# Spreading the PSUM banks of a Mamba-2 (SSD) pass: step sizes, gated output and output projection move to other banks

## The diff under test

The banks of three things move. The step sizes and their cumulative sums (24 columns) leave ps3 for columns 256 to 279 of ps6, whose columns 0 to 255 hold the scores C B^T. The transposes of the gated output leave ps2 for ps3. The output projection's two halves leave ps0 and ps1 for ps7 and ps0; ps7 also holds the diagonal part of y, ps0 also the part from the state. XO is 0, so the convolution stays in ps0 and ps1. Not shown: an assertion in `emit` that the order obeys the dependences, and the import of os with a switch that is off by default, which change nothing in the program that is built.

```diff
@@ -690,22 +698,22 @@
         P.op("act", I.copy(out=tm[:, sub, :], in_=psb[2][:, 0:768]), r=["ps2"], w=["tm%d" % sub])
         TM = ["tm%d" % sub]
         for k in range(8):
-            P.op("pe", I.matmul(ps[3][:, 0:8], lhsT=xT5[:, k, c0:c1], rhs=win[:, k, 2560:2568], start=(k == 0), stop=(k == 7)),
-                 r=XT + [WIN[k]], w=["ps3"])
-        P.op("dve", I.tensor_tensor(out=sm[:, 0:8], in0=ps[3][:, 0:8], in1=dtb[:], op=ALU.add), r=["ps3", "dtb"], w=["sm_%d" % bi])
+            P.op("pe", I.matmul(ps[6][:, 256:264], lhsT=xT5[:, k, c0:c1], rhs=win[:, k, 2560:2568], start=(k == 0), stop=(k == 7)),
+                 r=XT + [WIN[k]], w=["ps6"])
+        P.op("dve", I.tensor_tensor(out=sm[:, 0:8], in0=ps[6][:, 256:264], in1=dtb[:], op=ALU.add), r=["ps6", "dtb"], w=["sm_%d" % bi])
         P.op("act", I.activation(out=sm[:, 8:16], in_=sm[:, 0:8], func=AF.Exp), r=["sm_%d" % bi], w=["sm_%d" % bi])
         P.op("act", I.activation(out=dtt[:], in_=sm[:, 8:16], func=AF.Ln, bias=oneb[:, 0:1]), r=["sm_%d" % bi, "oneb"], w=["dtt_%d" % bi])
         P.op("dve", I.tensor_tensor(out=aa[:], in0=dtt[:], in1=aneg[:], op=ALU.mult), r=["dtt_%d" % bi, "aneg"], w=["aa_%d" % bi])
-        P.op("pe", I.matmul(ps[3][:, 8:16], lhsT=CFs(tri_n), rhs=aa[:], start=True, stop=True), r=["aa_%d" % bi, "cf"], w=["ps3"])
-        P.op("pe", I.matmul(ps[3][:, 16:24], lhsT=CFs(ones_n), rhs=aa[:], start=True, stop=True), r=["aa_%d" % bi, "cf"], w=["ps3"])
-        P.op("dve", I.tensor_scalar(out=sm[:, 16:24], in0=ps[3][:, 8:16], scalar1=-1.0, scalar2=None, op0=ALU.mult),
-             r=["ps3"], w=["sm_%d" % bi])
-        P.op("act", I.activation(out=sm[:, 24:32], in_=ps[3][:, 8:16], func=AF.Exp), r=["ps3"], w=["sm_%d" % bi])
-        P.op("dve", I.tensor_tensor(out=sm[:, 32:40], in0=ps[3][:, 16:24], in1=sm[:, 16:24], op=ALU.add),
-             r=["ps3", "sm_%d" % bi], w=["sm_%d" % bi])
+        P.op("pe", I.matmul(ps[6][:, 264:272], lhsT=CFs(tri_n), rhs=aa[:], start=True, stop=True), r=["aa_%d" % bi, "cf"], w=["ps6"])
+        P.op("pe", I.matmul(ps[6][:, 272:280], lhsT=CFs(ones_n), rhs=aa[:], start=True, stop=True), r=["aa_%d" % bi, "cf"], w=["ps6"])
+        P.op("dve", I.tensor_scalar(out=sm[:, 16:24], in0=ps[6][:, 264:272], scalar1=-1.0, scalar2=None, op0=ALU.mult),
+             r=["ps6"], w=["sm_%d" % bi])
+        P.op("act", I.activation(out=sm[:, 24:32], in_=ps[6][:, 264:272], func=AF.Exp), r=["ps6"], w=["sm_%d" % bi])
+        P.op("dve", I.tensor_tensor(out=sm[:, 32:40], in0=ps[6][:, 272:280], in1=sm[:, 16:24], op=ALU.add),
+             r=["ps6", "sm_%d" % bi], w=["sm_%d" % bi])
         P.op("act", I.activation(out=sm[:, 40:48], in_=sm[:, 32:40], func=AF.Exp), r=["sm_%d" % bi], w=["sm_%d" % bi])
         P.op("dve", I.tensor_tensor(out=sm[:, 48:56], in0=sm[:, 40:48], in1=dtt[:], op=ALU.mult), r=["sm_%d" % bi, "dtt_%d" % bi], w=["sm_%d" % bi])
-        P.op("act", I.activation(out=sm[:, 56:64], in_=ps[3][:, 16:24], func=AF.Exp), r=["ps3"], w=["sm_%d" % bi])
+        P.op("act", I.activation(out=sm[:, 56:64], in_=ps[6][:, 272:280], func=AF.Exp), r=["ps6"], w=["sm_%d" % bi])
         o_t, _w = CF[tri_n]
         tri_b = bass.AP(cf.tensor, cf.offset + o_t, [list(cf.ap[0]), [0, 8], [1, 128]])
         P.op("dve", I.tensor_tensor(out=abc[:], in0=tri_b, in1=bc8(aa, 128), op=ALU.mult), r=["aa_%d" % bi, "cf"], w=["abc_%d" % bi])
@@ -788,24 +796,26 @@
             P.op("dve", I.scalar_tensor_tensor(out=ygn[:, g * 256:(g + 1) * 256], in0=y0[:, g * 256:(g + 1) * 256],
                                                scalar=ss2[:, 4 + g:5 + g], in1=ssn[:, g * 256:(g + 1) * 256],
                                                op0=ALU.mult, op1=ALU.mult), r=["y0_%d" % bi, "ss2_%d" % bi, "ssn"], w=["ygn_%d" % bi])
+        YB = 3
         for k in range(4):
-            P.op("pe", I.transpose(out=psb[2][:, k * 128:(k + 1) * 128], in_=ygn[:, k * 128:(k + 1) * 128], identity=CBs("ident")),
-                 r=["ygn_%d" % bi, "cb"], w=["ps2"])
+            P.op("pe", I.transpose(out=psb[YB][:, k * 128:(k + 1) * 128], in_=ygn[:, k * 128:(k + 1) * 128], identity=CBs("ident")),
+                 r=["ygn_%d" % bi, "cb"], w=["ps%d" % YB])
         sl = sub % 2
         hs_ = 0
         mixS = A["mixS"][sl]
-        P.op("act", I.copy(out=mixS[:], in_=psb[2][:, 0:512].rearrange("p (k t) -> p k t", k=4)),
-             r=["ps2"], w=["mixS%d" % sl])
+        P.op("act", I.copy(out=mixS[:], in_=psb[YB][:, 0:512].rearrange("p (k t) -> p k t", k=4)),
+             r=["ps%d" % YB], w=["mixS%d" % sl])
         P.dma("sp", xres[sl][:], xsrc_rows, w=["xres"])
         for half in range(2):
+            ob = (7, 0)[half]
             for k in range(8):
                 lh = mixT[:, k, tokrow0:tokrow0 + 128] if k < 4 else mixS[:, k - 4, :]
-                P.op("pe", I.matmul(ps[half][:, 0:512], lhsT=lh,
+                P.op("pe", I.matmul(ps[ob][:, 0:512], lhsT=lh,
                                     rhs=wout[:, k, half * 512:(half + 1) * 512], start=(k == 0), stop=(k == 7)),
-                     r=["mixA", "mixS%d" % sl, WOUT[k]], w=["ps%d" % half])
-            P.op("dve", I.tensor_tensor(out=hout[hs_][:, half * 512:(half + 1) * 512], in0=ps[half][:, 0:512],
+                     r=["mixA", "mixS%d" % sl, WOUT[k]], w=["ps%d" % ob])
+            P.op("dve", I.tensor_tensor(out=hout[hs_][:, half * 512:(half + 1) * 512], in0=ps[ob][:, 0:512],
                                         in1=xres[sl][:, half * 512:(half + 1) * 512], op=ALU.add),
-                 r=["ps%d" % half, "xres"], w=["hout%d" % hs_])
+                 r=["ps%d" % ob, "xres"], w=["hout%d" % hs_])
         P.dma("sp", hbuf.ap()[hb_row0:hb_row0 + 128, :], hout[hs_][:], r=["hout%d" % hs_], w=["hbuf_%d" % hb_row0])
 
     def ssd_pass(A, prompt, s):
@@ -822,12 +832,13 @@
                 rmsnorm_to_xT(x_prompt.ap()[tb + sub * 128:tb + (sub + 1) * 128, :], sub % 2, gmix, "gmix",
                               dst3=xT5[:, :, sub * 128:(sub + 1) * 128], dst_tag="xT5_%d_%d" % (tp_, sub), pb=2)
             XTall = ["xT5_%d_%d" % (tp_, x) for x in range(4)]
+            XO = 0
             for ch in range(8):
                 u = ch % 2
                 for k in range(8):
-                    P.op("pe", I.matmul(ps[u][:, 0:512], lhsT=win[:, k, 1536 + ch * 128:1536 + (ch + 1) * 128],
-                                        rhs=xT5[:, k, :], start=(k == 0), stop=(k == 7)), r=XTall + [WIN[k]], w=["ps%d" % u])
-                P.op("act", I.copy(out=pre[u][:, 3:515], in_=ps[u][:, 0:512]), r=["ps%d" % u], w=["pre%d" % u])
+                    P.op("pe", I.matmul(ps[XO + u][:, 0:512], lhsT=win[:, k, 1536 + ch * 128:1536 + (ch + 1) * 128],
+                                        rhs=xT5[:, k, :], start=(k == 0), stop=(k == 7)), r=XTall + [WIN[k]], w=["ps%d" % (XO + u)])
+                P.op("act", I.copy(out=pre[u][:, 3:515], in_=ps[XO + u][:, 0:512]), r=["ps%d" % (XO + u)], w=["pre%d" % u])
                 P.op("pool", I.tensor_copy(out=pre[u][:, 0:3], in_=halo[:, ch, 0:3]), r=["halo"], w=["pre%d" % u])
                 P.op("dve", I.tensor_scalar(out=cacc[u][:], in0=pre[u][:, 3:515], scalar1=cw[:, 3, ch:ch + 1], scalar2=cbias[:, ch:ch + 1],
                                             op0=ALU.mult, op1=ALU.add), r=["pre%d" % u, "cw", "cbias"], w=["cacc%d" % u])
```

More of the change, by code:

```diff
@@ L1 @@
 import contextlib
+import os
 import numpy as np
@@ L234, in emit @@
             glob.append(order)
+        pos = {}
+        for order in glob:
+            for o in order:
+                pos[o] = len(pos)
+        for order in glob:
+            for o in order:
+                for d in o.deps:
+                    assert pos[d] < pos[o], ("schedule violates dependency", d.gidx, o.gidx)
         self.ops = {e: [] for e in ENGS}
@@ L477, in build @@
     dbg = dout("dbg", [128, 8 * 2048 + 16], F32) if debug_out else None
-    P = Prog(nc)
+    P = Prog(nc, reorder=not os.environ.get("NOREORDER"))
     st = contextlib.ExitStack()
@@ L574, in build @@
     WOUT = ["wout%d" % k for k in range(8)]
-    import os
     copy_jobs = []
```

## What the kernel has to compute

```python
def rmsnorm(x, g):
    xf = x.astype(jnp.float32)
    xf = xf * lax.rsqrt(jnp.mean(xf * xf, axis=-1, keepdims=True) + RMS_EPS)
    return xf.astype(x.dtype) * g

def in_proj(h, pos, norm_mix, w_in):
    u = rmsnorm(h, norm_mix) @ w_in
    q, k, v, z, xbc, dt_raw = jnp.split(u, IN_SPLITS, axis=-1)
    b, s = h.shape[:2]
    q = rope(q.reshape(b, s, N_KV_HEADS, Q_PER_KV, HEAD_DIM), pos) * ATT_SCALE
    k = rope(k.reshape(b, s, N_KV_HEADS, HEAD_DIM), pos)
    v = v.reshape(b, s, N_KV_HEADS, HEAD_DIM)
    return q, k, v, z, xbc, dt_raw

def ssd_chunked(x, dt, A, Bm, Cm, h0):
    f32 = jnp.float32
    x, Bm, Cm, h0 = x.astype(f32), Bm.astype(f32), Cm.astype(f32), h0.astype(f32)
    b, s, h, p = x.shape
    q = min(SSD_CHUNK, s)
    nc = -(-s // q)
    pad = nc * q - s

    def chunks(t):
        t = jnp.pad(t, ((0, 0), (0, pad)) + ((0, 0),) * (t.ndim - 2))
        return t.reshape((b, nc, q) + t.shape[2:])

    x, dt, Bm, Cm = chunks(x), chunks(dt), chunks(Bm), chunks(Cm)
    a_cum = jnp.cumsum(dt * A, axis=2)
    causal = jnp.tril(jnp.ones((q, q), dtype=bool))
    seg = a_cum[:, :, :, None, :] - a_cum[:, :, None, :, :]
    decay = jnp.exp(jnp.where(causal[:, :, None], seg, -jnp.inf))
    cb = jnp.einsum('bcihn,bcjhn->bcijh', Cm, Bm)
    y_diag = jnp.einsum('bcijh,bcjhp->bcihp', cb * decay * dt[:, :, None], x)
    to_end = jnp.exp(a_cum[:, :, -1:] - a_cum) * dt
    chunk_states = jnp.einsum('bcjhn,bcjh,bcjhp->bchpn', Bm, to_end, x)
    chunk_decay = jnp.exp(a_cum[:, :, -1])

    def step(hc, inp):
        dec, st = inp
        return dec[:, :, None, None] * hc + st, hc

    h_final, h_prev = lax.scan(step, h0, (jnp.moveaxis(chunk_decay, 1, 0),
                                          jnp.moveaxis(chunk_states, 1, 0)))
    h_prev = jnp.moveaxis(h_prev, 0, 1)
    y_off = jnp.einsum('bcihn,bchpn,bcih->bcihp', Cm, h_prev, jnp.exp(a_cum))
    y = (y_diag + y_off).reshape(b, nc * q, h, p)[:, :s]
    return y, h_final

def ssm_branch(z, xbc, dt_raw, conv_prefix, h0, conv_w, conv_b, dt_bias, a_log, d_skip, ssm_norm):
    b, s = z.shape[:2]
    xbc, conv_state = causal_conv(xbc, conv_prefix, conv_w, conv_b)
    xs = xbc[..., :D_SSM].reshape(b, s, N_SSM_HEADS, SSM_HEAD_DIM)
    Bm = xbc[..., D_SSM:D_SSM + SSM_GROUPS * D_STATE].reshape(b, s, SSM_GROUPS, D_STATE)
    Cm = xbc[..., D_SSM + SSM_GROUPS * D_STATE:].reshape(b, s, SSM_GROUPS, D_STATE)
    Bm = jnp.repeat(Bm, HEADS_PER_SSM_GROUP, axis=2)
    Cm = jnp.repeat(Cm, HEADS_PER_SSM_GROUP, axis=2)
    dt = jax.nn.softplus(dt_raw.astype(jnp.float32) + dt_bias.astype(jnp.float32))
    A = -jnp.exp(a_log.astype(jnp.float32))
    y, h_final = ssd_chunked(xs, dt, A, Bm, Cm, h0)
    y = y + d_skip.astype(jnp.float32)[:, None] * xs.astype(jnp.float32)
    y = y.reshape(b, s, D_SSM) * jax.nn.silu(z.astype(jnp.float32))
    yg = y.reshape(b, s, SSM_GROUPS, D_SSM // SSM_GROUPS)
    yg = yg * lax.rsqrt(jnp.mean(yg * yg, axis=-1, keepdims=True) + RMS_EPS)
    y = yg.reshape(b, s, D_SSM).astype(z.dtype) * ssm_norm
    return y, conv_state, h_final

def out_and_mlp(h, att, ssm, w_out, norm_mlp, w_up, w_down):
    h = h + jnp.concatenate([att, ssm], axis=-1) @ w_out
    u = jax.nn.relu(rmsnorm(h, norm_mlp) @ w_up)
    return h + (u * u) @ w_down
```

## The kernel as it stood

| | before |
|---|---|
| time, median of 3 runs | 3908.8 us |
| the three runs | 3908.29, 3908.8, 4002.42 us |
| time of the profiled execution | 3903.9 us |
| its span (slowest core, core 7) | 3902.3 us |
| spans of the eight cores | 3876.6 to 3902.3 us |
| mean granted TensorE clock | 0.731 to 0.734 |
| PE / DVE / ACT / POOL busy | 64% / 37% / 34% / 21% |
| PE / DVE / ACT busy in 1000 to 1100 us (SSD pass) | 61.0 / 59.0 / 52.3 us of 100 |

### Profiler output for the unedited kernel

How to read it: one execution, slowest core, us unless ns; L and a number is a source line. 1 busy time by engine, 2 the same in 40 slices (tenths; PEclk the granted TensorE clock), 3 DMA queues, 4 the chain that set the end, 5 groups by cost and what they waited for, 6 DMA issues and landing times.

```text
span 3902.3 us, 48986 instructions; the slowest of 8 cores (3876.6 to 3902.3 us)
## 1 busy us (share of the span) xinstructions
PE 2502.1 (64%) x14860; PEld 1352.7 (35%) x14860; DVE 1454.1 (37%) x2249; ACT 1315.4 (34%) x2619; POOL 829.2 (21%) x1166
## 2 busy tenths in 40 slices
PE   1233776565655334776455655466459999999998
PEld 0121221222322111221122322464236665666656
DVE  1121666645543111666645543123312222222211
ACT  1232222345543232222345543564213232232322
POOL 2006554111112006554111112000101111111111
PEclk9675555677777665555677777555679999999999
DMA  9997000110101997000110101453591001010000
GB/s 155 184 184 84 1 1 1 49 65 33 48 29 60 196 195 96 1 1 1 49 65 33 46 31 48 152 190 108 137 155 44 33 34 44 23 44 33 33 33 23
DMA packets 130171, 267.20 MB, mean 68 GB/s; under 512 B 63638, under 2 KB 89494, under 8 KB 122620
## 3 DMA queue, kind: packets, MB, share of 16 engines
q1 hardware_dynamic: 63660, 166.77, 13.4%
q10 hardware_dynamic: 6736, 66.87, 9.0%
q0 software_dynamic: 59520, 30.43, 6.4%
HBM read 246.27 MB, written 115.04 MB: 93 GB/s over the span
## 4 chain that ended last, share of the span: by engine, by line
PE 43%; DMA 17%; DVE 15%; issue 11%; ACT 9%; POOL 3%; another core or an unknown queue 1%; SPq 0%; DVEq 0%; ACTq 0%; POOLq 0%
PE ps L36 43%; DVE sb_arena L36 14%; DMA k_prompt<-sb_arena 9%; ACT sb_arena L36 7%; POOL sb_arena L36 3%; DMA sb_arena<-cache_k 2%; DMA sb_cw<-conv_w 2%; DMA sb_xs<-x_prompt 1%; DMA sb_arena<-w_up 1%; ACT L36 1%; DVE sb_xn L36 1%; DMA sb_arena<-state_ssm 1%; DMA sb_arena<-cache_v 1%; SPq L36 0%
## 5 line engine op out<-in xcount | busy, mean ns | idle before, releaser
L36 PE MATMUL ps<-sb_arena 128*128 128x256 bf16 (+7 forms) x11858 | 1900.3, 312 | 417.7 <-ACT sb_arena L36 149.1
L36 PEld LDWEIGHTS ps<-sb_arena 128*128 128x128 bf16 (+2 forms) x11858 | 1033.4, 110 | 1284.8 <-issue 893.2
L36 ACT ACTIVATE sb_arena<-ps 128x512 f32<-128x512 f32 (+4 forms) x857 | 427.3, 502 | 1111.7 <-PE ps L36 828.2
L36 POOL TENSOR_TENSOR sb_arena<-sb_arena,sb_cb 128x512 bf16<-128x512 bf16 (+1 forms) x384 | 352.6, 960 | 278.3 <-ACT sb_arena L36 278.3
L36 PE MATMUL ps<-sb_arena,sb_cf 1*64 1x512 f32 (+3 forms) x400 | 250.5, 757 | 241.4 <-DVE sb_arena L36 241.4
L36 ACT COPY sb_arena<-ps 128x1024 bf16<-128x1024 bf16 (+6 forms) x406 | 266.7, 683 | 340.1 <-PE ps L36 331.5
L36 PE MATMUL ps<-sb_cb,sb_arena 128*128 128x128 bf16 x1040 | 122.2, 278 | 322.9 <-DVE sb_arena L36 135.9
L36 POOL TENSOR_TENSOR sb_arena<-sb_arena 128x512 bf16<-128x512 f32 (+2 forms) x202 | 219.0, 1084 | 470.8 <-ACT sb_arena L36 321.8
L36 DVE TENSOR_TENSOR sb_arena<-sb_arena 128x512 bf16<-128x512 f32 (+4 forms) x300 | 171.4, 571 | 369.9 <-ACT sb_arena L36 360.2
L36 DVE TENSOR_TENSOR sb_arena<-sb_arena,ps 65x256 f32<-65x256 f32 (+3 forms) x364 | 225.1, 619 | 206.9 <-PE ps L36 199.9
L36 PE MATMUL ps<-sb_arena,sb_xT 128*128 128x512 bf16 (+1 forms) x560 | 156.3, 438 | 143.6 <-ACT sb_xT L36 143.5
(11 more groups left out here) (68 smaller groups left out, 1390.5 us busy)
## 6 DMA issues: line engine op xcount, KB each, us to landing
sb_xs<-x_prompt SPq DMA_DIRECT2D x64, 512.0 KB
k_sample<-cache_k ACTq DMA_DIRECT2D x16, 2040.0 KB, 25.3
v_sample<-cache_v ACTq DMA_DIRECT2D x16, 2040.0 KB, 17.8
hbuf<-sb_arena SPq DMA_DIRECT2D x33, 512.0 KB
sb_xres<-x_prompt SPq DMA_DIRECT2D x32, 512.0 KB
sb_arena<-cache_k SPq DMA_DIRECT2D x16, 1024.0 KB
sb_arena<-cache_v SPq DMA_DIRECT2D x16, 1024.0 KB
y_prompt<-sb_arena SPq DMA_DIRECT2D x32, 512.0 KB
```

The source lines that it names most:

```text
L36: fn = lambda e: getattr(e, name)(*a, **kw)
```

## Forecast, written ahead of the run

It took a chain of short steps over all engines, none full, to bound the two SSD passes. Gains of 46 and 84 us make 130; 3908.8 - 130 + 22 is about 3800 us, range 3735 to 3885.

## Timing with the edit

Faster: a run takes 2.2% less time than it did.

The kernel went from a median of 3909.3 to one of 3829.8 us (10 runs each); the ratio of the times is 0.9779, 95% interval 0.9734 to 0.9824. The interval contains 0.98, so that the kernel is faster is clear, and that it is faster by over 2% is likely but not settled on this chip. The ratio compares executions in which both dies kept their clock, which is why it is a little lower than the quotient of the medians. On another chip the same kernel had the ratio 0.9733 (0.9650 to 0.9817). The profiled execution took 3810.8 us.

The account below looks back on a forecast made before the run.

Parts of the forecast that it names:

- 84 us at 6 tile borders: Between tiles in the SSD passes: with ps2 free, norms run under the chunks; some 14 of 15.4 us go per border, 84 us.
- 46 us in the steps between chunks: Between chunks of one tile: the state update no longer waits for the projection's second half; 1.9 us for each of 24 steps.
- I give back 22 us, an estimate: Inside the chunks: the norms now compete for ACT and DVE, which costs an estimated 22 us of the gain.
- 130 - 22 = 108 us: Two SSD passes: 46 us between chunks and 84 us at borders sum to 130 us, less 22 us given back.
- The rival: Step sizes share ps6 with scores: loop of 23 against 19.2 us costs 91 us; with contention 4000 us; slower-by-over-2% chance 0.08.
- a whole tile takes 108.8 us (975.54 to 1084.35): Profile reading for the SSD passes: one whole tile lasts 108.8 us, beside output projections that start 19.2 us apart.
- Should not move: Outside the SSD passes: the rest of the program (attention, sample, MLP) was expected to keep its time.

## Afterwards

### Why the prediction was right, and which of its terms were off

The prediction said 3800 us (3735 to 3885), faster by over 2% with a chance of 0.70. The time fell by 2.2% (ratio 0.9779, interval 0.9734 to 0.9824; another chip 0.9733, 0.9650 to 0.9817), which is 3822 us from 3908.8. Below, a step goes from the add behind one chunk's output projection to that of the next chunk of the same tile (24 steps in the two SSD passes), and a border from a tile's last such add to the next tile's first (6 borders).

**The main cause is that two PSUM banks stopped tying stages together, at the tile borders above all: of the 102.4 us that came off the two SSD passes, 80.2 lie at the borders.** In this kernel each of PSUM's eight banks has one name and is waited for as a whole. With the four RMSNorms' transposes and the gated output's in one bank (ps2), the next tile's norms stood behind the last chunk, and the convolution behind them. Before, 15.4 us lay between a tile's last projection and the next convolution; after, 0.95 us. With the gated output's transposes put back in ps2, and all else as after, the six borders took 402.1 us instead of 339.0: 63 us for this bank. The steps were 31.8 us shorter there (419.6 against 451.4), so beside the other moves this one was worth 31 us net.

**The other cause is the output projection's second half leaving the bank of the state update.** Moving the two halves alone, from ps0 and ps1 to ps7 and ps0, took the kernel before to 3829 us (3895 us beside it): 50.3 us in the 24 steps and 16.5 us at the six borders, 66.8 us in all. The other moves without this one, that is the kernel after with the halves put back in ps0 and ps1, took 82.0 us off the same sums. So which of the two causes weighs more depends on which is made first.

**"84 us at 6 tile borders" (the 15.4 us before a tile's convolution shrink by some 14).** Right in size: the gap shrank by 14.45 us, and the borders by 80.2 us in all (419.2 to 339.0), because from the convolution to the next tile's first add a border became 1 us longer (core 7). Not quite right in cause: the prediction gave all of it to the norms leaving ps2, but with the halves alone the gap had already fallen to 12.1 us, and the borders by 16.5 us. Why the norms end 3.3 us sooner with the halves moved was not isolated.

**"46 us in the steps between chunks" (the state update leaves the chain).** The mechanism and the size were right when it is measured by itself: 50.3 us (473.6 to 423.3). The two matmuls that read the state started 2.28 us behind the end of the second half's add before, and 0.15 us with the halves moved alone, in all 24 steps; that is 51 us. The update and its waits cost 2.1 us a step and not only the 1.9 us of its own pieces. In the whole change only 22.2 us of it were left.

**"I give back 22 us, an estimate".** This was the weakest term: no row stands behind its size, so that it came near is luck. The steps took 28.1 us more in the whole change than with the halves alone (451.4 against 423.3). The sign and the place were right, the reason was incomplete: the prediction named only the norms' work on ScalarE and VectorE. The forecast of 130 - 22 = 108 us stands against 102.4 us in the SSD passes, and the rest of the distance to 3822 us lies in the other stages and in the spread between executions.

Two things that lengthen the steps were found. One is the norms: with those of two tiles of each prompt left out, the steps were 4.7 us shorter in all, 1.2 us a tile, which makes 7 us for six tiles. Tiles with norms under their steps also took longer than tile 3, which has none (56.9 against 54.9 us for three steps, means of the eight cores and both passes), but that difference does not measure the norms: in the kernel before no norm lay under any step, and tiles 0 to 2 took 59.9 us against tile 3's 57.1. With the step sizes back in ps3 and the gated output in ps7, tiles 1 and 2 had norms under them and took the same 54.5 us as tile 3. What a norm costs depends on where in the engines' lists it stands. The timeline shows one that does cost. PE in the kernel after, the end of a second half and what follows:

```profile
915.21 3.95 PE L37 MATMUL ps<-sb_arena 128*128 128x512 bf16 x20
919.42 0.61 PE L37 MATMUL ps<-sb_cb,sb_xn 128*128 128x128 bf16 x8 [0.27 <-DVE sb_xn L37]
...
922.12 0.58 PE L37 MATMUL ps<-sb_arena 128*128 128x256 bf16 x2 [2.09 <-DVE sb_arena L37]
```

and VectorE from there:

```profile
917.21 0.69 DVE L37 TENSOR_TENSOR sb_arena<-ps,sb_xres 128x512 f32<-128x512 f32 x1
917.87 1.41 DVE L37 SCALAR_TENSOR_TENSOR sb_xn<-sb_xs,sb_ssq,sb_gmix 128x1024 bf16<-128x1024 f32 x1
920.09 1.28 DVE L37 SCALAR_TENSOR_TENSOR sb_xn<-sb_xs,sb_ssq,sb_gmix 128x1024 bf16<-128x1024 f32 x1 [0.81 <-ACT sb_ssq L37]
921.29 0.68 DVE L37 TENSOR_TENSOR sb_arena<-ps,sb_xres 128x512 f32<-128x512 f32 x1
...
923.03 0.42 DVE L37 TENSOR_TENSOR sb_arena<-ps,sb_arena 128x256 f32<-128x256 f32 x1
...
923.62 0.42 DVE L37 TENSOR_TENSOR sb_arena<-ps,sb_arena 128x256 f32<-128x256 f32 x1
923.95 2.14 DVE L37 SCALAR_TENSOR_TENSOR sb_arena<-sb_arena,ps 128x128 bf16<-128x128 f32 x5
926.81 0.69 DVE L37 TENSOR_TENSOR sb_arena<-ps,sb_arena 128x512 f32<-128x512 f32 x1 [0.72 <-PE ps L37]
927.42 0.15 DVE L37 TENSOR_TENSOR sb_arena<-ps,sb_dtb 128x8 f32<-128x8 f32 x1
```

The row x20 that ends at 919.16 holds the last matmuls of the projection's second half; only transposes of a norm follow before 922.12. The add of that half stands behind a norm's multiply in VectorE's fixed order; that waits 0.81 us more for its statistic from ScalarE, runs 1.28 us, and the add starts only at 921.29. Some 2 us of this step are a norm's.

The other is the freedom of the chunks' own first transposes, which used to wait for the previous chunk's gated output in the same bank. In tile 3, which has no norms under it in any of these kernels, the three steps took 54.8 us after, 53.1 us with the gated output back in ps2, 52.9 us with the gated output in ps2 and the norms in ps3, and 52.8 us with the kernel after and that wait put back as a dependence (core 7, first pass). With the step sizes in ps3 and the gated output in ps7, where these transposes are free too, it took 54.5 us. That is about 1.9 us a tile, 15 us if it holds in all 8 tiles, which is an estimate. Together with the norms it makes 22 of the 28.1 us measured; the other 6 us are open. With the wait put back, which also holds the norms to the last chunk, the steps of the whole kernel fell from 451.4 to 431.1 us. Why the early transposes lengthen the steps was not isolated; the lists of all engines come out in another order with each such change, so part of it may be the scheduler's order and no cost of the transposes themselves.

**The rival: step sizes and scores in one bank make a longer loop, 4000 us.** It did not come. With the step sizes back in ps3 and the gated output in ps7 the steps were 7.5 us shorter in all, and the kernel took 3781.5, 3787.7 and 3815.4 us; without norms under the steps the shared bank cost nothing (with the halves moved and the gated output in ps2, 419.6 us with step sizes and scores in one bank, 423.3 us without). The loop exists: in the rows above the eight products end at 926.09 and the add of the next step sizes, the last row, follows at 927.42. But it fits into a step.

**A reading that is off: "a whole tile takes 108.8 us (975.54 to 1084.35)".** These two rows are the projections of a tile's last chunk and of the next tile's third. The fourth came at 1104.61 in the kernel before, so a tile took 129.1 us. No term of the sum uses the figure.

**The rest of the program.** "Should not move" holds within the noise: the MLP 1082.6 and 1082.7 us; the middle stage 638.4 and 641.1 us in the first pair of profiles (means of the cores), with 633.5 us for the same kernel on another chip, and 633.3 to 637.6 us in the other changed kernels. The sample stage (394.8 before; 403.4 and 399.6 after) may have lost some us; that stays open.

The Trainium skill, "Perfetto Trace Analysis", section Matmul Optimizations, advises to see that all eight PSUM banks are in use. This kernel used all eight before and after; the runs here show that who shares a bank with whom was worth 102 us. The Trainium skill, "PSUM — Partial Sum Buffer", section "PSUM bank collisions raise a hardware error", says that two engines that are in one bank and quadrant at a time collide even at different addresses, and that the program has to guard against it by bank and quadrant. By that rule the free columns of a bank in use still mean a wait in the program. No run here shows a collision; the waits by bank are what this kernel's names impose.

### What to carry to other kernels

When a stage is a chain and no engine is full, list for every PSUM bank (or any single buffer) which stages write it, and ask which of them comes a tile later: a bank shared by the end of one tile and the prologue of the next holds back the whole prologue. Gains from such moves do not add: the halves alone took 66.8 us off steps and borders and the other two moves alone 82.0 us, together 102.4 us. Here work that is freed to move lands in the steps that the other move shortened. In a list that an engine runs in fixed order, work without urgency must not stand just ahead of the urgent: its own wait for another engine is added to the chain. And before the difference between two groups of tiles is put down to a cause, look whether the kernel without that cause has the same difference.

### What was not expected of the hardware

An activation table load took 1.283 us on average in every kernel here. A switch of the table costs ScalarE little more than that: in the kernel before, a SiLU started at 1207.33 and ran 0.60 us, the load ran from 1207.94 to 1209.22, and the next activation started at 1209.23, 1.30 us behind the SiLU. What the loads cost the program was not isolated. In the 24 steps (core 7) there were 48 of them in both kernels whose second projection half shares its bank with the state update, and 32 in all others. Of the chain of work that ended last they held 23.9 us there before, 14.1 us with the halves moved alone and 12.2 us after. So some of the 50.3 us of the halves may be theirs. But in the kernel after with the halves put back they held 4.0 us, and its steps were the longest of all, 486.5 us.

The steps and borders repeat to a fraction of a us: two executions of the same kernel on two chips had 451.4 and 451.3 us in the 24 steps, 339.0 and 338.8 us in the 6 borders, while their whole times differed by 15 us (3810.8 and 3795.3). The sample stage, where the DMA engines were busy for 0.45 of the time, varies from core to core: it took 387.8 to 400.4 us on the eight cores of one execution of the kernel before.
